# Rounding the filter transforms of a Mamba-Hyena block, and moving its step-size transposes, root spreads and last gate

## What was changed

Five things are changed together.

- The filter transforms of tiles 1 to 7 take three rounded products in place of one FP32 product. For this ScalarE rounds the folded taps into sd_hi, VectorE subtracts to get sd_lo, and the table's rounded parts, which the signal's transforms already used, are shared.
- The step sizes are turned (transposed) by quarters, each behind the next quarter's product, and no longer all at once behind the last quarter. The last root spread stands ahead of the context's step sizes.
- The first four rows are squared in the network's second layer and no longer in its third; the first spread stands ahead of the turns and the roots' copy ahead of the last sines. The spreads use two banks by turns.
- The gate of the last Hyena tile has its own place and waits for the folds, no longer for the products. In the other tiles the gate stands ahead of the third copy of the transposes. The third low part stands behind the last fold of the signal.
- GpSimd folds batch 1 ahead of a weight split.

```diff
@@ opening, tensor @@
         pe.wait_ge(S["net_ang"], 9)
+        self.spread(pe, 0)
         for k in range(4):
             self.turn(pe, k)
         modulation(6)
-        self.spread(pe, 0)
         modulation(7)
...
@@ opening, spread @@
-        pe.wait_ge(self.S["root_done"], self.QS.index(q) + 1)
+        i = self.QS.index(q)
+        pe.wait_ge(self.S["root_done"], i + 1)
+        if i > 2:
+            pe.wait_ge(self.keep["ssd"]["x_scaled"], KT * (i - 1))
...
@@ opening, scalar @@
-            if layer == 2:
+            if layer == 1:
                 for n in range(4):
                     self.square(act, n)
+            if layer == 2:
+                act.wait_ge(S["rstd_mm"], 1)
+                act.activation(self.rstd_copy, self.rstd(0), ACT.Copy).then_inc(S["rstd_kept"], 1)
...
@@ Spectra @@
+    def round_parts(self, act, ct, b):
+        n, count = self.number(ct, b), self.slots(b)
+        act.wait_ge(self.S["folded"], 2 * n + 2)
+        act.activation(self.sd_hi[:, :, 0:count], self.sd[:, :, 0:count], ACT.Copy).then_inc(self.S["rounded"], 1)
+
+    def keep_low(self, dve, ct, b):
+        n, count = self.number(ct, b), self.slots(b)
+        dve.wait_ge(self.S["rounded"], n - BATCHES + 2)
+        dve.tensor_tensor(self.sd_lo[:, :, 0:count], self.sd[:, :, 0:count], self.sd_hi[:, :, 0:count].bitcast(F32), ALU.subtract).then_inc(self.S["low_kept"], 1)
+
+    def transform_rounded(self, pe, ct, b, pair, hi, lo):
+        n = self.number(ct, b)
+        pe.wait_ge(self.S["low_kept"], n - BATCHES + 2)
+        width = P * self.slots(b)
+        for k, part in enumerate((0, 1, 1, 0)):
+            at = k % 2 * 2 * P
+            out = pair[:, k // 2, at:at + width]
+            sd_hi, sd_lo = (u[:, part, 0:self.slots(b)].rearrange("p s c -> p (s c)") for u in (self.sd_hi, self.sd_lo))
+            pe.matmul(out, hi[:, k], sd_hi, start=True, stop=False)
+            pe.matmul(out, hi[:, k], sd_lo, start=False, stop=False)
+            ins = pe.matmul(out, lo[:, k], sd_hi, start=False, stop=True)
+        ins.then_inc(self.S["dft_mm"], 1)
...
@@ ssd, tensor @@
-        def dt_transposes():
+        def dt_transposes(q):
 
-            pe.wait_ge(S["dt_kept"], QUARTERS + 1)
-            for n in range(NCH):
+            pe.wait_ge(S["dt_kept"], FIRST.index(q) + 1)
+            if q == FIRST[0]:
+                pe.wait_ge(S["x_scaled"], KT)
+            for n in O.chunks(q):
                 rows = 2 * W2 if n < CTX_AT else W2
                 ins = pe.matmul(ow[:, n // 16, W2 * (n % 16):W2 * (n % 16) + W2], dtT[0:rows, n * P:(n + 1) * P], fours[0:rows], start=True, stop=True)
-            ins.then_inc(S["dt_tr"], 1)
+            if q == LAST_Q:
+                ins.then_inc(S["dt_tr"], 1)
...
             if q == CTX_Q:
+                O.spread(pe, LAST_Q)
+                dt_transposes(FIRST[n - 1])
                 project_dt(q)
-                O.spread(pe, LAST_Q)
                 project((0, q))
             else:
                 project((0, q), (lambda: O.spread(pe, FIRST[n + 1])) if q != LAST_Q else None)
+                if n:
+                    dt_transposes(FIRST[n - 1])
                 project_dt(q)
-        dt_transposes()
+        dt_transposes(LAST_Q)
         project((0, OWN_Q))
...
@@ hyena, tensor @@
         def spectrum(ct, b):
-            pe.wait_ge(S["tables"], 32)
+            pe.wait_ge(spectra.S["low_kept"], 1)
             wait_pair(("f", ct, b))
-            spectra.transform(pe, ct, b, pair(("f", ct, b)), fwd)
+            spectra.transform_rounded(pe, ct, b, pair(("f", ct, b)), fwd_hi, fwd_lo)
...
@@ hyena, scalar; the same ahead of the other four middles that follow @@
+                if tail:
+                    spectra.round_parts(act, ct, 1)
                 middle((ct, X1, 1))
...
                 keep_transposes(ct, 1)
+            if tail:
+                act.wait_ge(S["mm"], JOB[(ct - 1, ZH, 0)] + 1)
+                if more:
+                    act.wait_ge(S["pq_done"], 2 * ROUNDS * ct)
+                else:
+                    act.wait_ge(spectra.S["folded"], 2 * spectra.number(KT - 1, BATCHES - 1) + 2)
+                after(act, S["yh_done"], ct - 1)
+                done(act.activation(zh_place(ct - 1), bank((ct - 1, ZH, 0)), ACT.Silu), "zs_done")
+                act.sem_inc(pj_free[place_of((ct - 1, ZH, 0))[1]], 1)
             if more:
                 keep_transposes(ct, 2)
...
-            if tail:
-                act.wait_ge(S["mm"], JOB[(ct - 1, ZH, 0)] + 1)
-                act.wait_ge(S["pq_done"], 2 * ROUNDS * ct)
-                after(act, S["yh_done"], ct - 1)
-                done(act.activation(zh, bank((ct - 1, ZH, 0)), ACT.Silu), "zs_done")
-                act.sem_inc(pj_free[place_of((ct - 1, ZH, 0))[1]], 1)
...
@@ hyena, vector; the same ahead of the other convolves of X1, and behind weigh(ct, 4) @@
+                if tail:
+                    spectra.keep_low(dve, ct, 1)
                 convolve((ct, X1, 1))
...
                 fold(ct, 2)
-                fold(ct, 3, (1, 2))
+                fold(ct, 3, (1,))
+                low_part(ct, 2)
...
@@ hyena, gpsimd @@
-            if more:
-                split_behind(ct, X1)
             if both:
                 spectra.fold(pool, ct, 1)
+            if more:
+                split_behind(ct, X1)
```

More of the change, by code:

```diff
@@ L251, in __init__ @@
         self.row_ps, self.mod_ps = quad[:, 0], tr[:, 1]
-        self.root_banks = [tr[:, 0]] + [quad[:, n] for n in range(4)]
+        self.root_banks = [tr[:, 0], quad[:, 0], quad[:, 1], quad[:, 0], quad[:, 1]]
         self.S = named(nc, "a", "net_in c_in small_in cleared silu_done net_mm net_ang ang_done sin_done net_out v_step prep ada_mm rows_kept mod_mm mod_done "
@@ L413, in scalar @@
                 done.start(act.activation(self.hT[:, c * self.THIRD:(c + 1) * self.THIRD], self.ang[:, c], ACT.Sin), "sin_done")
-        act.wait_ge(S["rstd_mm"], 1)
-        act.activation(self.rstd_copy, self.rstd(0), ACT.Copy).then_inc(S["rstd_kept"], 1)
     def square(self, act, n):
@@ L484, in __init__ @@
         self.first_fwd = Carve(keep["arena"], FIRST_FWD_AT, ARENA)(4, P)
-        self.deltas, self.taps, self.sd, self.segments = place(P), place(2, 2, P), place(2, 2, P), place(3, 4, P)
-        self.S = named(nc, "f", "table_in deltas_in taps_mm windowed weighed folded dft_mm kept combined stored")
+        self.deltas, self.taps = place(P), place(2, 2, P)
+        self.sd_lo = Carve(keep["arena"], place.at, place.at + 4 * P)(2, 2, P, dt=F32R)
+        self.sd, self.segments = place(2, 2, P), place(3, 4, P)
+        self.S = named(nc, "f", "table_in deltas_in taps_mm windowed weighed folded dft_mm kept combined stored rounded low_kept")
         self.loaded = [nc.alloc_semaphore(f"f_loaded{n}") for n in range(2)]
@@ L548, in wait_taps, with transform @@
         pe.wait_ge(self.S["weighed"], self.number(ct, b) + 1)
-    def transform(self, pe, ct, b, pair, fwd=None):
-        n = self.number(ct, b)
-        if fwd is None:
-            fwd = self.first_fwd
-            pe.wait_ge(self.S["table_in"], 16)
+    def round_parts(self, act, ct, b):
[7 more added lines that the diff above has]
+    def transform_rounded(self, pe, ct, b, pair, hi, lo):
+        n = self.number(ct, b)
+        pe.wait_ge(self.S["low_kept"], n - BATCHES + 2)
[8 more added lines that the diff above has]
+        ins.then_inc(self.S["dft_mm"], 1)
+    def transform(self, pe, ct, b, pair):
+        n = self.number(ct, b)
+        fwd = self.first_fwd
+        pe.wait_ge(self.S["table_in"], 16)
         pe.wait_ge(self.S["folded"], 2 * n + 2)
@@ L1605, in hyena @@
     low = Carve(arena, REST_AT, REST_AT + SEQ)(QUARTERS, 2, 2 * P, dt=F32R)
+    keep["spectra"].sd_hi = Carve(arena, place.at, place.at + 4 * P)(2, 2, P, dt=F32R)
     fwd, inv = place(4, P), place(4, BLOCK)
@@ L1620, in hyena @@
     keep["late"] = F.rearrange("p b t c -> p (b t c)")
-    S = named(nc, "h", "tables fwd_hi fwd_lo tr_hi f_in mm cv_mid tap_mid zs_done v_step u_done su_done y_skip fold_done tr_mm tr_used dft_mm prod pq_done tree y_done yh_done yh_out f_late")
+    S = named(nc, "h", "tables tr_hi f_in mm cv_mid tap_mid zs_done v_step u_done su_done y_skip fold_done tr_mm tr_used dft_mm prod pq_done tree y_done yh_done yh_out f_late")
     B, pj_free = keep["ssd"], keep["pj_free"]
@@ L1676, in dft_mms, with zh_place @@
         return DFT[use] + 1
+    def zh_place(ct):
+        return zh if ct < KT - 1 else spectra.taps[:, 0].rearrange("p a b -> p (a b)")
     def yh_place(ct):
@@ L1774, in transform @@
             use = ("dft", ct, r)
-            pe.wait_ge(S["fwd_lo"], 1)
+            pe.wait_ge(spectra.S["low_kept"], 1)
             pe.wait_ge(S["tr_used"], QUARTERS * ct + 2 * (g + 1))
@@ L1923, in scalar @@
             if more:
+                if tail:
+                    act.wait_ge(spectra.S["low_kept"], 1)
+                    spectra.round_parts(act, ct, 0)
                 middle((ct, X1, 0))
```

(40 more changed lines are left out.)

## The computation

```python
def hyena_filters(L, w1, b1, w2, b2, w3, b3, w4, freq):
    ...
    h = jnp.sin(fr * (h @ w3 + b3))
    h = (h @ w4).astype(jnp.float32)
    deltas = jnp.abs(jnp.linspace(HY_MIN_DECAY, HY_MAX_DECAY, HY_W, dtype=jnp.float32))
    window = jnp.exp(-t * deltas)
    return h[:, :HY_W] * window, h[:, HY_W:] * window

def bidir_fft_conv(u, h_f, h_b, skip):
    ...
    U = jnp.fft.rfft(u.astype(jnp.float32), n=2 * L, axis=1)
    F = jnp.fft.rfft(filt, n=2 * L, axis=0)
    y = jnp.fft.irfft(U * F[None], n=2 * L, axis=1)[:, :L]
    return (y + u.astype(jnp.float32) * skip).astype(u.dtype)

def ssd_direction(xs, dt_raw, Bm, Cm, dt_bias, a_log, d_skip, h0):
    dt = jax.nn.softplus(dt_raw.astype(jnp.float32) + dt_bias)
    ...

def reference(...):
    ...
        p_x = (rmsnorm(x, norm_w[l]) * (1.0 + scale_x[:, None]) + shift_x[:, None]) @ w_in[l]
        ...
        y_hx = hyena_mixer(p_x[..., COL_HY:], grid_row_conv, *hy_p)
        x = x + gate_x[:, None] * (merge_groups(p_x, y_sx, y_hx, gnorm_w[l]) @ w_out[l])
    ...
    return rmsnorm(x, final_norm_w)
```

## Baseline

| | |
|---|---|
| three runs | 1151.95, 1153.13, 1269.99 us |
| profiled execution, its own time | 1150.0 us |
| its span on the slowest core | 1148.2 us |
| the other cores' spans | 1119.8 to 1147.5 us |
| busy: PE, PE weight loads | 1086.9 us (95%), 871.0 us |
| busy: DVE, ACT, POOL | 728.2, 432.5, 339.2 us |
| granted TensorE clock, mean of the slowest core | 0.952 |

### Profiler output for the unedited kernel

One profiled execution on the slowest core, in us unless ns is written; L12 is line 12 of the kernel. 1 busy time (PEld: TensorE's weight loads), 2 busy tenths in 40 slices (PEclk: granted clock), 3 DMA queues, 4 the chain that ended last, 5 costly groups with the idle time before them and its releaser, 6 DMA issues.

```text
span 1148.2 us, 14938 instructions; the slowest of 8 cores (1119.8 to 1148.2 us)
## 1 busy us (share of the span) xinstructions
PE 1086.9 (95%) x5460; PEld 871.0 (76%) x5460; DVE 728.2 (63%) x1262; ACT 432.5 (38%) x792; POOL 339.2 (30%) x281
## 2 busy tenths in 40 slices
PE   4787999999999999999999999999999999998897
PEld 1354888888887888888788888888888888887543
DVE  4685388577784476666557566675665856657435
ACT  2675333432446444242332424334253343432011
POOL 0300110001102200110443545435454453543501
PEclk9898788889999999999899999999999999999989
DMA  9991202012023210101522524325253242425920
GB/s 283 326 310 55 66 26 74 24 55 78 24 49 93 67 40 19 42 24 25 161 87 63 166 76 151 98 70 149 72 167 101 72 148 76 145 77 186 249 115 37
DMA packets 56730, 119.08 MB, mean 104 GB/s; under 512 B 5834, under 2 KB 25484, under 8 KB 55506
## 3 DMA queue, kind: packets, MB, share of 16 engines
q1 hardware_dynamic: 47746, 91.47, 26.2%
q0 software_dynamic: 5120, 16.78, 5.0%
q10 hardware_dynamic: 3792, 9.87, 2.7%
HBM read 97.85 MB, written 20.25 MB: 103 GB/s over the span
## 4 chain that ended last, share of the span: by engine, by line
PE 79%; DVE 7%; DMA 6%; issue 3%; ACT 2%; POOL 2%; SPq 1%; POOLq 0%; DVEq 0%; ACTq 0%
PE pj L148 51%; PE quad L559 5%; PE pj L835 3%; PE quad L874 3%; DMA buffer<-in_ada_w 2%; PE tr L544 2%; PE tr L865 2%; DMA buffer<-in_x_t 2%; PE pj L2257 1%; PE quad L904 1%; DMA buffer<-in_x_rows 1%; PE quad L1781 1%; PE quad L1782 1%; PE quad L1783 1%; PE quad L1791 1%
## 5 line engine op out<-in xcount | busy, mean ns | idle before, releaser
L148 PE MATMUL pj<-buffer,buffer 128*128 128x512 f32 (+1 forms) x3120 | 695.2, 380 | 7.0 <-DVE buffer L1381 6.9
L148 PEld LDWEIGHTS pj<-buffer,buffer 128*128 128x128 f32 x3120 | 551.2, 194 | 117.3 <-DVE buffer L1381 15.1
L1897 ACT ACTIVATE buffer<-pj,buffer 128x512 f32<-128x512 f32 (+1 forms) x72 | 54.3, 754 | 284.3 <-PE pj L148 274.3
L2009 DVE SCALAR_TENSOR_TENSOR buffer<-pj,buffer,buffer 128x504 f32<-128x504 f32 (+1 forms) x72 | 51.3, 713 | 173.4 <-ACT buffer L1897 138.8
L799 POOL TENSOR_TENSOR buffer<-buffer,buffer 128x1024 fp32r<-128x1024 f32 x20 | 48.6, 2432 | 296.0 <-ACT buffer L1072 296.0
L2152 POOL TENSOR_TENSOR buffer<-buffer,buffer 128x1024 fp32r<-128x1024 f32 x31 | 75.8, 2446 | 146.4 <-ACT buffer L1881 145.8
L1086 ACT ACTIVATE buffer<-pj,buffer 128x512 f32<-128x512 f32 (+1 forms) x52 | 37.8, 726 | 201.6 <-PE pj L148 167.2
L1243 DVE SCALAR_TENSOR_TENSOR buffer<-pj,buffer,buffer 128x504 f32<-128x504 f32 (+2 forms) x52 | 35.5, 683 | 105.0 <-ACT buffer L1086 104.6
L2162 POOL TENSOR_TENSOR buffer<-buffer 128x512 f32<-128x512 f32 x32 | 41.3, 1292 | 148.1 <-DVE buffer L2031 148.1
L2159 POOL DMA_INDIRECT buffer<-scratch_f_spec,buffer x64 | 63.6, 993 | 32.0 <-issue 24.4
L559 PE MATMUL quad<-buffer,buffer 128*128 128x256 f32 (+1 forms) x320 | 69.0, 358 | 1.6 <-POOL buffer L609 1.6
(11 more groups left out here) (210 smaller groups left out, 1397.6 us busy)
## 6 DMA issues: line engine op xcount, KB each, us to landing
buffer<-in_w_in SPq DMA_DIRECT2D x52, 512.0 KB, 4.3
scratch_f_spec<-buffer SPq DMA_DIRECT2D x64, 256.0 KB, 2.4
buffer<-in_x_rows SPq DMA_DIRECT2D x16, 512.0 KB, 15.4
buffer<-in_w_out ACTq DMA_DIRECT2D x8, 1024.0 KB, 17.6
buffer<-in_ada_w SPq DMA_DIRECT2D x3, 2048.0 KB, 18.4
buffer<-in_x_t SPq DMA_DIRECT2D x3, 2048.0 KB, 18.9
buffer<-in_filt_w SPq DMA_DIRECT2D x33, 128.0 KB
buffer<-in_ada_w SPq DMA_DIRECT2D x8, 512.0 KB, 5.6
```

The source lines that it names most:

```text
L148: ins = pe.matmul(out, w[:, a, k], x[b][:, k, at:at + width], start=(k == 0 and n == 0), stop=(k == KT - 1 and n == 2))
L1897: act.activation(conv_of(job), bank(job), ACT.Identity, bias=c[:, 3:4], scale=c[:, 1:2]).then_inc(S["cv_mid"], 1)
L2009: done(dve.scalar_tensor_tensor(a[:, :, 1:GRID_W], b[:, :, 0:GRID_W - 1], c[:, 0:1], a[:, :, 1:GRID_W], ALU.mult, ALU.add), "tap_mid")
```

## Measured

Change in run time: +0.54%.

The changed kernel takes 1153.39 us (median of 20 runs), the kernel before 1146.92 us (20 runs beside them). The ratio is 1.0054, 95% interval 1.0032 to 1.0077: a small loss, where 1138 us was forecast. Medians in this document are of all runs; ratios and their intervals go by the fast runs alone and can differ from the quotient of the medians. The profiled execution took 1155.01 us; its cores span 1127.5 to 1153.2 us.

The account below looks back on a forecast made before the run. TensorE was taken to bound the steady stretch, waits of PE the opening and output stage. Gains of 3 + 5.4 + 5 = 13.4 us, about 15 us with moved fold and low part, gave 1138 us, range 1126 to 1150.

Parts of the forecast that it names:

- the Hyena stage: Convolution stage: 3.7 us net saved by rounded transforms, against 3.5 us of waits over 7 tiles; comes out even.
- The opening: Before the Hyena tiles: earlier root spread saves about 3 us, step-size transposes by quarters 5.4 us.
- The earlier squares: In the first stage, in the opening: squaring rows earlier was counted as nothing.
- The products of the transforms: Filter transforms, seven tiles: 112 full-width ones save 7.6 us, 28 narrow ones lose 3.9 us; net 3.7 us.
- The waits in front of the transforms: Between fold and transform: copy and subtraction, some 0.7 us each, nearly use up the slack; 0.5 us a tile, 3.5 us.
- The moved gate and low part: Moved fold and low part raise the summed gain from 13.4 us to about 15 us.
- The output stage: At the end: the gate's 6.6 us wait on the last products goes, block sum is next obstacle; 5 us come off.

## Review

### Why the prediction was wrong

The prediction was 1138 us, a gain of some 15 us; measured was a loss of 0.5%, 1153.4 us beside 1146.9 us. The main cause is the Hyena stage, forecast to come out even: it takes PE 23.1 us longer on the core compared (core 5, 1141.8 us before, 1153.2 us after), while the opening and the output stage give 11.7 us. Of the 23.1 us, 11.0 lie in the first Hyena tile, where ScalarE stood in front of weights not yet loaded, and 11.8 in six later periods of a tile, 70.36 us before and 72.33 us after. In the later tiles PE waits for VectorE: 0.81, 0.28 and 0.50 us at and behind two of the rounded transforms, and 0.56 us at the first taps (the products that make the filter, ahead of each transform). With the whole Hyena stage as before and everything else as changed, the kernel took 1133.6 us beside 1147.6 us, a ratio of 0.9857.

**The opening: right in kind, 1.5 us better.** Forecast were 3 us from spreading the roots (the factors of the norm) of the last quarter earlier and 5.4 us from the step-size transposes by quarters, 8.4 us in all. The scaling of the last quarter began at 97.2 us in place of 103.6 us, that quarter's last projection ended 4.5 us sooner, the block of transposes shrank from 36 instructions to 8, and the own tile's product started 9.9 us sooner. The earlier squares were counted as nothing. With them PE waited 6.9 us in place of 3.8 us ahead of the network's third layer, and that was made up by 50 us into the run.

**The products of the transforms: near.** The filter transforms took three rounded products in place of one FP32 product. Forecast was a saving of 3.7 us for seven tiles; measured were 0.29 us on each full batch (two slots, 256 columns) and a loss of 0.48 us on the narrow one (128 columns), 0.7 us a tile, 5 us in all.

**The waits in front of the transforms: the first step that failed.** The prediction saw that a copy and a subtraction now stand between the fold and the transform, and put 0.5 us a tile on it, with the third batch as the tight one. In the kernel after PE waited 0.50 us in front of the third batch's transform, 0.81 us in front of the second's, and 0.28 us at the taps behind it. The chain of the second batch cost 1.5 us a tile, as its removal shows, and by difference that of the third about 0.7 us. In the second the fold had been moved ahead of GpSimd's weight split, so that the split ran just when VectorE subtracted: the subtraction took 2.21 us in place of the 0.69 us that it takes in the other full batches. When GpSimd was made to start its split behind the subtraction, it took 0.69 us again and the period of a tile fell from 72.33 to 70.86 us; with FP32 transforms and no rounding at all it was 70.91 us. So the rounding alone is about even, as forecast, and the overlap of the two operations was its whole net loss, 1.4 to 1.5 us a tile, some 9 us over six periods.

The Trainium skill, page "SBUF — State Buffer", section "Who interferes with whom", says that a VectorE instruction with two SBUF inputs contends with a GpSimd instruction that reads SBUF, and that issue order decides which of the two blocks. The trace agrees: the split ran from 717.86 to 720.26 us, and the subtraction, started at 718.60 us, ended at 720.81 us, 0.55 us behind it.

**The moved gate and low part: a sign missed, the second step that failed.** The forecast counted the moved low part, with the moved fold, as a gain of 1.6 us and gave no reason. The gate now stands ahead of ScalarE's third copy of the transposes, and VectorE's third low part of the signal behind the last product and folds, 0.68 and 0.76 us, and the first taps of the next tile wait for it, 0.56 us in each tile. With gate and low part put back together the period fell from 72.33 to 71.67 us, 4 us over six periods.

**The first Hyena tile: left out of the sum, the third step that failed.** One line of the change moves ScalarE's split of the next weights ahead in the first tile too. The transfer of these weights had not been issued when ScalarE came to it, ScalarE stood 14.1 us in front of it, and the convolution behind it in the queue held PE's bank. With this one line put back the tile's stretch fell from 40.4 to 32.8 us (29.4 us before). Of the remaining 3.4 us, 1.9 us go when rounding, gate and low part are put back as well; what is left was not taken apart.

Of the 11.0 us that this stretch lost, PE's waits account for 6.9 us (5.25 + 4.14 us, against 2.30 + 0.23 us before). The rest is the clock. The next view is of busy time by stretches: window, its length, PE busy with its instructions, the same of PEld, DVE, ACT and POOL, then the granted clock. The first two lines are the kernel after, the third one the kernel before at the same work.

```profile
546.00:552.00 6.00, 6.00 (x18) 4.75 (x19) 4.63 (x9) 0.43 (x2) 4.39 (x4) 0.66 0.67 207
...
558.00:564.00 6.00, 5.44 (x19) 4.30 (x20) 2.48 (x4) 0.63 (x1) 2.98 (x4) 0.52 0.24 53
```

```profile
550.00:556.00 6.00, 6.00 (x29) 4.94 (x28) 4.44 (x4) 2.90 (x6) 2.38 (x1) 1.00 0.17 64
```

Behind each stop the granted clock of PE was 0.66 and 0.52 over these 6 us, so part of them went at 1.2 GHz, half of the full 2.4 GHz, and 24 projections took 7.73 and 7.63 us where they otherwise take 5.7 us. That is why the stop in the first tile cost more than its waits.

**The output stage: right in kind, the size not the same on every core.** The forecast was that the last gate's wait goes, that the block sum is the next obstacle, and that 5 us come off. On cores 0 to 4 the gate held PE for 5.9 to 7.7 us before; after, gate and block sum together held it for 0.5 to 3.3 us, so 3.3 to 5.9 us came off these waits. On the core compared (core 5) the gate's wait was only 3.04 us before; after it was 0.52 us, and the block sum held PE for 4.11 us, with a granted clock of 0.57 over the 3.5 us behind it. There the two waits grew. The last two stretches of this core still gave 1.6 us net (3.4 gained, 1.8 lost), because another wait was absent: before, PE stood 5.83 us in front of the last tile's last transposes, with a granted clock of 0.51 over the 6 us behind, since a copy of ScalarE's came late, ahead of which ScalarE had stood idle for 7.32 us. This wait is 1.1 to 5.8 us on the cores of the kernel before and on none in the kernel after, where others of 0.2 to 3.1 us came up behind that place; in kernels with gate and low part put back it is there again, 1.1 to 7.0 us. So the move that lengthened the other tiles' periods went with a gain in the last tile, which the forecast did not name and no run here measures alone.

### What to carry to other kernels

Before an engine's operation is moved ahead in its queue, look at what it waits for at the new place: everything behind it in order waits too, and a load that lands in time for the old place may not be issued yet at the new one. When a chain with no slack is lengthened by two short operations, cost them with what the other engines run at that moment, and above all what GpSimd reads while VectorE reads two operands. Sum a repeated stage per tile, since 0.5 us in a period is 3.5 us over seven tiles, and judge it by the interval between the same matmuls, which on the core compared was steady to 0.1 us, while the median moves with the clock of another stage.

### What the runs showed of the hardware

- A VectorE subtraction of 128x512 with both inputs in SBUF took 0.69 us alone and 2.19 to 2.21 us with a GpSimd subtraction over 128x1024 (2.40 us) started 0.7 us before it.
- Rounded products of 128 columns went at 1.29 us for twelve, 107 ns each, and those of 256 columns at 120 ns from start to start, so halving the columns saved 13 ns of 120. FP32 products of 128 columns went at 0.81 us for four, two instructions each, 101 ns per instruction.
- After a wait of 4 to 5 us the granted clock was 0.52 to 0.66 over the next 6 us (0.57 over the 3.5 us behind the wait for the block sum). From 564 to 570 us it was 1.00 again.
